# Eight SwiGLU feed-forward phases: nine of eleven down products by a seven-product identity, and gate and up tiles drained one bank at a time

## The chip, the cores and the metric

The kernel runs on one core of one Trainium2 chip. The metric is the device time of one execution in microseconds (us).

## The reference

A float32 model on 256 tokens of width 1024. After two layers of another block (attention, recurrence, MLP, a gated projection) come four layers of the block that the change is about. Each has a feed-forward ahead of its mixer and one behind it, so there are eight; `D_FF_2` is 2816.

```python
def swiglu(x, w_gate_up, w_down):
    g, u = jnp.split(x @ w_gate_up, 2, axis=-1)
    return (jax.nn.silu(g) * u) @ w_down
...
    h = h + 0.5 * swiglu(rms_norm_2(h, norm_ffn1[i]), ffn1_w_gate_up[i], ffn1_w_down[i])
    ...                                  # mixer i: stick, moba, mla, stick
    h = h + 0.5 * swiglu(rms_norm_2(h, norm_ffn2[i]), ffn2_w_gate_up[i], ffn2_w_down[i])
```

## The kernel before

Every weight arrives in 1 MB chunks (128 partitions x 2048 float32) in the order of use. SyncE loads chunk k into one of six `raw` slots as soon as `lo_done` says that the chunk six before has been split. To keep float32 accuracy on float32r products, each chunk is split in two: ScalarE copies it to `w_hi` (L204, `split_hi`), VectorE subtracts to get `w_lo` (L211, `split_lo`); both have three slots, and ScalarE waits until TensorE has used the chunk three before (`chunk_used`). Each product is three matmuls: high by high, low by high, high by low.

A feed-forward phase (`ffn_pe`, `ffn_act`, `ffn_dve`) works on eleven pairs of hidden tiles (`PAIRS_B` = 11; a pair is 256 hidden units). A pair takes a gate chunk, an up chunk and a down chunk. `up` makes two tiles of 128 hidden units from a chunk, each in its own PSUM bank: 8 matmuls of 512 columns (L522) and 8 of 256 (L527). Gate uses banks `tb` 0 and 1, up `tb` 2 and 3. ScalarE copies the banks' low halves out (L664 gate, L674 up), VectorE adds the high halves (L706, L717), scales the gate by the norm's row factors (L475), ScalarE applies SiLU (L668), VectorE multiplies (L724), and the hidden pair is split into `hid` (L678 on ScalarE, L728 on VectorE). `down` then adds the pair's product (256 tokens x 256 hidden x 1024) into the four `acc` banks: 8 blocks of 128 x 128 by 128 x 512, 24 matmuls (L306 to L308). TensorE runs one pair ahead: in a turn it makes the tiles of pair t+1 and then the down product of pair t.

Nothing reorders the work: each engine goes through its own written order and waits on semaphores. A phase begins with the norm (`norm_pe` to `factor_dve`), whose last VectorE result `diag` (L465) goes through a small product (`spread`, L404) and comes back as `rb`. It ends with `residual` (L504), which adds the four `acc` banks into `h`; ahead of the last block of the last down product TensorE transposes finished halves of `h` for the next phase (`flip_lower`, L341), which waits for the second of these additions. One chunk at each phase's end is split by GpSimd (`pool_lo`, L247), as soon as ScalarE has made its high part and all earlier low parts are done.

Of the kernel before, what the change touches and what calls it, by code (L numbers as in the profile page):

```python
# [103 lines left out]
def write(nc, known, stream, x, pT, positions, gains, gains_T, lam_qk, lru_cols, gates, consts, out):  # L104
# [5 lines left out]
    with ctx:  # L110
# [24 lines left out]
        keep_hi = sb("keep_hi", [P, 2, CAUSAL], f32r)  # L135
# [18 lines left out]
        f_act, f_hid, f_gate, f_up, f_bg, f_bu, f_sum = [cut(512 * i, 512) for i in range(7)]  # L154
# [474 lines left out]

        def ffn_pe(pe, f, c, n):  # L630
            base, bg = HT[("ffn", f)], BG[("ffn", f)]
# [5 lines left out]
            def turn(i, first=False):  # L637
                for j in range(2):
                    if not (first and j == 0):
                        pe.wait_ge(hid_p, bg + 1 + j + 2 * i)  # L640
                    up(pe, c + 2 + 3 * j, UP_0, i)
                    if n == BRIDGE + 1 and first and j == 0:
                        spread(pe, n, acc[:, 3, 0:SEQ])
                    pe.wait_ge(hid_v, base + 1 + j + 2 * i)
                    up(pe, c + 3 + 3 * j, UP_1, i)
                    if first and j == 0:
                        pe.wait_ge(*when("rb", n))
                    pe.wait_ge(hid_lo, base + 1 + j + 2 * i)
                    down(pe, c + 4 + 3 * j, j, i, first=first and j == 0)

            turn(0, True)
            repeat(pe, (PAIRS_B - 1) // 2, f == 2 * DEPTH_B - 1, turn, 1)
            pe.wait_ge(hid_lo, base + PAIRS_B)
            down(pe, c + CHUNKS_FFN - 1, (PAIRS_B - 1) % 2, last=True, before_last=flip_lower(pe, n),
                 by_tile=f == 2 * DEPTH_B - 1)

        def ffn_act(act, f, c, n):
            base, bg = HT[("ffn", f)], BG[("ffn", f)]

            def low_gate(k, j, i=0):  # L660
# [1981 lines left out]
```

## Time and profile before

| | us |
|---|---|
| median of 3 runs (2572.96 to 2573.12) | 2573.09 |
| the profiled execution | 2573.08 |
| its span, first to last instruction | 2571.3 |
| TensorE busy | 2558.3 |
| VectorE busy | 1671.1 |
| ScalarE busy | 1399.0 |
| GpSimd busy | 95.2 |
| one steady turn of a feed-forward phase | 16.61 |

The granted TensorE clock is 0.999 over the span. PE is TensorE's matmuls, PEld its weight loads, DVE is VectorE, ACT ScalarE, POOL GpSimd. A matmul's own duration overlaps that of the next; the pace is read from the starts.

### The profile page before, as it was taken

The numbers are of one execution on the slowest core, as the hardware profiler recorded it, in microseconds if no ns is written. First come the engines' busy times: TensorE is split into PE (matmuls) and PEld (weight loads), VectorE is DVE, ScalarE is ACT, GpSimd is POOL, SyncE is SP. The second block draws the span as 40 slices with busy tenths as digits, with TensorE's granted clock in tenths as the row PEclk, the third lists the DMA queues.
The fourth block names the chain that finished last, engine by engine and source line by source line (L and its number), as shares of the span: only waits on it lengthen the run. The fifth ranks groups of instructions, "written<-read, shape, count | busy, mean of one in ns | idle before, by whom it ended". The sixth has DMA issues, their size and how long they took to land.

```text
span 2571.3 us, 38155 instructions
## 1 busy us (share of the span) xinstructions
PE 2558.3 (99%) x14868; PEld 2226.7 (87%) x14868; DVE 1671.1 (65%) x1794; ACT 1399.0 (54%) x1673; POOL 95.2 (4%) x68
## 2 busy tenths in 40 slices
PE   9999999999999999999999999999999999999998
PEld 9888898888889988888898888888888888898887
DVE  7765687656666666666666766666766666665765
ACT  7644576446545664454466544545654454465544
POOL 4000000001000000000000000000000000000000
PEclk9999999999999999999999999999999999999999
DMA  7455444554555445555543555554345555543551
GB/s 293 146 198 196 167 156 180 189 188 175 210 183 181 146 148 189 186 183 194 193 156 127 197 191 185 185 191 180 130 158 196 182 180 194 190 157 118 193 195 66
DMA packets 63929, 454.37 MB, mean 177 GB/s; under 512 B 7136, under 2 KB 7392, under 8 KB 9424
## 3 DMA queue, kind: packets, MB, share of 16 engines
q1 hardware_dynamic: 62496, 449.34, 48.5%
q0 software_dynamic: 896, 3.05, 0.3%
q8 instruction: 78, 1.28, 0.2%
q10 hardware_dynamic: 432, 0.48, 0.1%
q14 instruction: 27, 0.22, 0.0%
HBM read 451.79 MB, written 1.05 MB: 176 GB/s over the span
## 4 chain that ended last, share of the span: by engine, by line
PE 97%; DVE 1%; ACT 1%; DMA 0%; issue 0%; SPq 0%; ACTq 0%; DVEq 0%
PE tb L522 28%; PE tb L527 15%; PE acc L306 10%; PE acc L307 10%; PE acc L308 10%; PE acc L272 3%; PE acc L274 2%; PE acc L275 2%; PE acc L522 1%; PE acc L949 1%; PE acc L951 1%; PE tb L341 1%; PE acc L950 1%; PE acc L1049 1%; PE acc L1050 1%; PE acc L1051 1%
## 5 line engine op out<-in xcount | busy, mean ns | idle before, releaser
L211 DVE TENSOR_TENSOR w_lo<-raw,w_hi 128x2048 fp32r<-128x2048 f32 x415 | 952.5, 2298 | 291.3 <-ACT w_hi L204 290.7
L204 ACT ACTIVATE w_hi<-raw 128x2048 fp32r<-128x2048 f32 x424 | 810.4, 1913 | 308.8 <-PE acc L308 275.1
L522 PE MATMUL tb<-xT,w_hi 128*128 128x512 f32 x3168 | 792.1, 392 | 0.0
L522 PEld LDWEIGHTS tb<-xT,w_hi 128*128 128x128 f32 x3168 | 576.4, 189 | 108.5 <-DVE big L717 0.3
L527 PEld LDWEIGHTS tb<-xT,w_lo 128*128 128x128 f32 x3168 | 432.1, 190 | 31.0
L527 PE MATMUL tb<-xT,w_lo 128*128 128x256 f32 x3168 | 441.7, 282 | 0.0
L306 PE MATMUL acc<-w_hi,cat 128*128 128x512 f32 x1024 | 402.6, 393 | 0.0
L307 PE MATMUL acc<-w_hi,cat 128*128 128x512 f32 x1024 | 399.8, 390 | 0.0
L308 PE MATMUL acc<-w_lo,cat 128*128 128x512 f32 x1024 | 398.7, 389 | 0.0
L308 PEld LDWEIGHTS acc<-w_lo,cat 128*128 128x128 f32 x1024 | 192.3, 188 | 41.1
L306 PEld LDWEIGHTS acc<-w_hi,cat 128*128 128x128 f32 x1024 | 192.7, 188 | 38.8 <-DVE cat L728 2.7
L307 PEld LDWEIGHTS acc<-w_hi,cat 128*128 128x128 f32 x1024 | 192.8, 188 | 34.9
L664 ACT ACTIVATE big<-tb 128x512 f32<-128x512 f32 x80 | 47.7, 596 | 263.7 <-PE tb L527 263.7
L674 ACT ACTIVATE big<-tb 128x512 f32<-128x512 f32 x88 | 52.7, 599 | 214.8 <-PE tb L527 214.8
L272 PE MATMUL acc<-xT,w_hi 128*128 128x256 f32 x560 | 165.0, 295 | 0.4 <-DVE big L1138 0.4
L274 PE MATMUL acc<-xT,w_hi 128*128 128x256 f32 x560 | 158.3, 283 | 0.0
L275 PE MATMUL acc<-xT,w_lo 128*128 128x256 f32 x560 | 158.2, 282 | 0.0
L706 DVE TENSOR_TENSOR big<-tb,big 128x512 f32<-128x512 f32 x80 | 55.3, 691 | 142.7 <-ACT big L664 142.7
L717 DVE TENSOR_TENSOR big<-tb,big 128x512 f32<-128x512 f32 x88 | 60.8, 691 | 114.4 <-ACT big L674 114.4
L247 POOL TENSOR_TENSOR w_lo<-raw,w_hi 128x2048 fp32r<-128x2048 f32 x9 | 41.5, 4607 | 1987.7 <-ACT w_hi L204 1987.7
L272 PEld LDWEIGHTS acc<-xT,w_hi 128*128 128x128 f32 x560 | 107.0, 191 | 3.8 <-issue 1.4
L274 PEld LDWEIGHTS acc<-xT,w_hi 128*128 128x128 f32 x560 | 107.2, 191 | 1.6 <-issue 1.4
(364 smaller groups left out, 2985.1 us busy)
## 6 DMA issues: line engine op xcount, KB each, us to landing
raw<-in_stream SPq DMA_DIRECT2D x425, 1024.0 KB, 4.8
h<-in_x SPq DMA_DIRECT2D x4, 256.0 KB, 5.2
raw<-in_stream SPq DMA_DIRECT2D x2, 512.0 KB, 6.4
xn<-in_gates POOLq DMA_DIRECT2D x2, 512.0 KB, 6.7
gain<-in_gains POOLq DMA_DIRECT2D x2, 512.0 KB, 5.3
cst<-in_consts SPq DMA_DIRECT2D x1, 768.0 KB, 16.3
big<-in_pT POOLq DMA_DIRECT2D x2, 256.0 KB, 5.5
out<-xn SPq DMA_DIRECT2D x1, 512.0 KB, 2.7
```

What stands on the lines that cost most here:

```text
L204: act.activation(w_hi[:, k % SPLIT, :], raw[:, k % RAW, :], ACT.Copy).then_inc(hi_done, 1)
L211: dve.tensor_tensor(w_lo[:, k % SPLIT, :], raw[:, k % RAW, :], w_hi[:, k % SPLIT, :], ALU.subtract).then_inc(lo_done, 1)
L272: pe.matmul(dst(f), hi, src[:, kt, 0, :], start=kt == 0 and (after is None or f == 0), stop=False, skip_group_check=after is not None)
L274: pe.matmul(dst(f), hi, src[:, kt, 1, :], start=False, stop=False, skip_group_check=after is not None)
L275: last = pe.matmul(dst(f), lo, src[:, kt, 0, :], start=False, stop=kt == kts - 1, skip_group_check=after is not None)
L306: pe.matmul(dst(t, nn), a_hi, b_hi, start=start and kt == 0, stop=False)
L307: pe.matmul(dst(t, nn), a_lo, b_hi, start=False, stop=False)
L308: last = pe.matmul(dst(t, nn), a_hi, b_lo, start=False, stop=stop and kt == kts - 1)
L522: return pe.matmul(bank, w_hi[:, c % SPLIT, at:at + P], xT[:, kt, :, :].rearrange("p a t -> p (a t)"), start=first, stop=last)
L527: return pe.matmul(bank[:, 0:SEQ], w_lo[:, c % SPLIT, at:at + P], xT[:, kt, 0, :], start=False, stop=last)
L706: dve.tensor_tensor(two(f_sum), up_part(k or None, 0, 0), two(f_bg), ALU.add).then_inc(hid_p, 1)
L717: dve.tensor_tensor(two(f_up), up_part(k, 1, 0), two(f_bu), ALU.add).then_inc(hid_v, 1)
```

## The change

Nine of a phase's eleven down products are made by Strassen's identity. The pair's hidden matrix is four blocks of 128 x 128, the down chunk four of 128 x 512; instead of eight block products there are seven, of sums of blocks. Four sums of hidden blocks (`s_1` to `s_4`) are made by GpSimd in `ffn_pool`, four of weight blocks (`mix`) by VectorE from `raw` (`first_mixes`, `other_mixes`); both sets are split into high and low as well (ScalarE L788 and L791, VectorE L907 to L910 and L863). The seven products gather in seven banks. Six stay in PSUM for all nine pairs. The seventh shares bank `tb` 2 with the gate and up tiles and is added into SBUF (`apart`) each turn. So gate and up tiles have two banks, `tb` 2 and 3: each tile's bank must be drained (ScalarE L767, VectorE L842, 256 columns each) before the tile after next may start; `tile_free` is that wait. After the ninth pair the seven sums are copied out (`part_out`), combined (`join`) and added into `h` (`give`); the last two pairs use `down` as before. The stream of chunks is unchanged, and so are all other phases.

```diff
+        f_eight = cut(512, 8, P)
+        mix = cut(4096, CH)
+        parted = [cut(6144 + 512 * i, 512) for i in range(8)]
...
+        SEVEN, TILED = PAIRS_B - 2, PAIRS_B - 1
...
+        A_11, A_22, A_12, S_1, S_2, S_3, S_4 = range(7)
+        B_11, B_22, B_21 = 1, 2, 3
+        T_1, T_3, T_2, T_4 = range(4)
+        SEVEN_OF = [(A_12, "raw", B_21), (A_11, "raw", B_11), (S_4, "raw", B_22), (A_22, "mix", T_4),
+                    (S_1, "mix", T_1), (S_2, "mix", T_2), (S_3, "mix", T_3)]
+        SEVEN_BANK = [tb[:, 2, :], acc[:, 0, :], acc[:, 1, :], acc[:, 2, :], acc[:, 3, :], tb[:, 0, :], tb[:, 1, :]]
+        apart = parted[0]
...
+        def tile_free(eng, f, t, gate, u, i):
+            if WIDE_GATE if gate else WIDE_UP:
+                eng.wait_ge(tile_sum, WIDE * (TILED * f + t) + (0 if gate else 2 * WIDE_GATE) + 1 + u + 2 * WIDE * i)
...
+        def seven_products(pe, f, c, t, i=0, first=False, last=False):
+            s = c % SPLIT
+            pe.wait_ge(lo_done, c + 1 + RAW * i)
+            for m, (a, of, b) in enumerate(SEVEN_OF):
+                if m == 0:
+                    tile_free(pe, f, t, False, 0, i)
+                if m == 3:
+                    pe.wait_ge(mixes_lo, SEVEN * f + 1 + t + 2 * i)
+                if first and m == 5:
+                    pe.wait_ge(up_sum, f + 1)
+                a_hi, a_lo = [hid_seven[part][:, a * P:(a + 1) * P] for part in range(2)]
+                part = slice(512 * b, 512 * b + 512)
+                b_hi, b_lo = (w_hi[:, s, part], w_lo[:, s, part]) if of == "raw" else (mix_hi[:, part], mix_lo(b, s))
+                pe.matmul(SEVEN_BANK[m], a_hi, b_hi, start=first or m == 0, stop=False)
+                pe.matmul(SEVEN_BANK[m], a_lo, b_hi, start=False, stop=False)
+                ins = pe.matmul(SEVEN_BANK[m], a_hi, b_lo, start=False, stop=last or m == 0)
+                if m == 0:
+                    ins.then_inc(apart_done, 1)
+            ins.then_inc(chunk_used, 1)
...
+        def tiles(pe, c, i, wide_, free):
+            pe.wait_ge(hi_done, c + 1 + RAW * i)
+            s = c % SPLIT
+            for u in range(2):
+                free(u)
+                for kt in range(KT):
...
+                        up_high(pe, c, tile_bank(u), u, kt, kt == 0, False)
...
+                if u == 0:
+                    pe.wait_ge(lo_done, c + 1 + RAW * i)
+                for kt in range(KT):
+                    last = up_low(pe, c, tile_bank(u), u, kt, kt == KT - 1)
+                last.then_inc(chunk_used if u else tile_done, 1)
...
-            up(pe, c + 1, UP_1)
+            up(pe, c + 1, UP_0)
...
+            ups(0, 0, first=True)
+            pe.wait_ge(*when("rb", n))
+            products(0, 0, first=True)
+            ups(1, 0)
+            products(1, 0)
...
+            products(0, i, last=True)
+            ups(1, i)
+            pe.wait_ge(hid_l, PAIRS_B * f + SEVEN + 1)
+            pe.wait_ge(*when("parted", (f, 6)))
+            down(pe, c + 4 + 3 * SEVEN, 0, first=True)
+            pe.wait_ge(hid_l, PAIRS_B * f + PAIRS_B)
+            down(pe, c + CHUNKS_FFN - 1, 1, last=True, before_last=flip_lower(pe, n), by_tile=f == 2 * DEPTH_B - 1)
...
+            def part_out(m):
+                act.activation(parted[m], SEVEN_BANK[m], ACT.Copy).then_inc(*sig("parted", (f, m)))
+            def turn(t, i, first=False):
+                k = c + 4 + 3 * t
+                if first:
+                    tile(t, True, 0, i)
+                act.wait_ge(raw_full[k % RAW], 16 * (k // RAW + 1) + 16 * i)
+                act.wait_ge(chunk_used, k - SPLIT + 1 + RAW * i)
+                act.activation(w_hi[:, k % SPLIT, 512:CH], raw[:, k % RAW, 512:CH], ACT.Copy).then_inc(hi_done, 1)
+                act.wait_ge(mixes, SEVEN * f + 1 + t + 2 * i)
+                act.activation(mix_hi, mix, ACT.Copy).then_inc(mixes_hi, 1)
+                tile(t, True, 1 if first else 0, i)
+                act.wait_ge(sums, SEVEN * f + 1 + t + 2 * i)
+                act.activation(hid_seven[0], f_seven, ACT.Copy).then_inc(hid_h, 1)
+                if not first:
+                    tile(t, True, 1, i)
+                split_hi(act, c, 2 + 3 * t + SPLIT, i)
+                gate(t + 1, i)
+                tile(t, False, 0, i)
+                tile(t, False, 1, i)
+                split_hi(act, c, 3 + 3 * t + SPLIT, i)
...
+            low(0, f_bg, up_part(None, 0, 1))
             split_hi(act, c, SPLIT)
-            low_up(0, 1)
-            split_hi(act, c, 1 + SPLIT)
+            low(1, f_bu, up_part(0, 0, 1))
             spread_act(act, n, "ffn")
             gate(0)
+            turn(0, 0, first=True)
...
+            hidden_plain(SEVEN, 0)
+            for m in range(1, 4):
+                part_out(m)
+            tile(1, True, 0, i)
+            for m in range(4, 7):
+                part_out(m)
+            tile(1, True, 1, i)
+            split_hi(act, c, 2 + 3 + SPLIT, i)
+            gate(2, i)
+            tile(1, False, 0, i)
+            tile(1, False, 1, i)
+            split_hi(act, c, 3 + 3 + SPLIT, i)
+            hidden_plain(SEVEN + 1, 1)
+            split_hi(act, c, 4 + 3 + SPLIT, i)
...
+            def first_mixes(t, i=0):
+                k, r = raw_of(t)
+                dve.wait_ge(raw_full[k % RAW], 16 * (k // RAW + 1) + 16 * i)
+                if t or f:
+                    dve.wait_ge(mixes_lo, SEVEN * f + t + 2 * i)
+                dve.tensor_tensor(mix[:, 0:1024].rearrange("p (b e) -> p b e", b=2),
+                                  raw[:, k % RAW, 0:512].unsqueeze(1).to_broadcast([P, 2, 512]), r[:, 1:3, :],
+                                  ALU.subtract).then_inc(mix_1, 1)
+            def other_mixes(t, i=0):
+                k, r = raw_of(t)
+                dve.wait_ge(mix_1, SEVEN * f + 1 + t + 2 * i)
+                dve.tensor_tensor(mix[:, 1024:1536], r[:, 2, :], mix[:, 0:512], ALU.subtract).then_inc(mix_2, 1)
+                dve.wait_ge(mix_2, SEVEN * f + 1 + t + 2 * i)
+                dve.tensor_tensor(mix[:, 1536:2048], r[:, 3, :], mix[:, 1024:1536], ALU.subtract).then_inc(mixes, 1)
+            def apart_add(t, i=0):
+                dve.wait_ge(apart_done, SEVEN * f + 1 + t + 2 * i)
+                if t == 0 and isinstance(i, int) and i == 0:
+                    dve.tensor_copy(apart, SEVEN_BANK[0]).then_inc(apart_out, 1)
+                else:
+                    dve.wait_ge(apart_out, SEVEN * f + t + 2 * i)
+                    dve.tensor_tensor(apart, SEVEN_BANK[0], apart, ALU.add).then_inc(apart_out, 1)
+            def turn(t, i, first=False, last=False):
+                k, r = raw_of(t)
+                s = k % SPLIT
+                if first:
+                    tile(t, True, 0, i)
+                dve.wait_ge(hi_done, k + 1 + RAW * i)
+                dve.tensor_tensor(w_lo[:, s, 512:CH], raw[:, k % RAW, 512:CH], w_hi[:, s, 512:CH],
+                                  ALU.subtract).then_inc(lo_done, 1)
+                dve.wait_ge(mixes_hi, SEVEN * f + 1 + t + 2 * i)
+                dve.tensor_tensor(keep_mix[:, :], mix[:, 0:1024], mix_hi[:, 0:1024], ALU.subtract)
+                tile(t, True, 1 if first else 0, i)
+                dve.tensor_tensor(mix_lo(T_2, s), mix[:, 1024:1536], mix_hi[:, 1024:1536], ALU.subtract)
+                dve.tensor_tensor(mix_lo(T_4, s), mix[:, 1536:2048], mix_hi[:, 1536:2048], ALU.subtract).then_inc(mixes_lo, 1)
+                if not first:
+                    tile(t, True, 1, i)
+                hidden_lo(t, i)
+                gate(t + 1, i)
+                split_lo(dve, c, 2 + 3 * t + SPLIT, i)
+                tile(t, False, 0, i)
+                if not last:
+                    first_mixes(t + 1, i)
+                tile(t, False, 1, i)
+                hidden(t + 1, i)
+                apart_add(t, i)
+                if not last:
+                    other_mixes(t + 1, i)
+                split_lo(dve, c, 3 + 3 * t + SPLIT, i)
+            first_mixes(0)
+            other_mixes(0)
+            sum_(0, f_sum, f_bg, up_part(None, 0, 0), gate_sum)
+            split_lo(dve, c, SPLIT)
+            sum_(1, f_up, f_bu, up_part(0, 0, 0), up_sum)
+            gate(0)
...
+            def give(t, nn, of, c_):
+                hv = h[:, t, nn * 512:(nn + 1) * 512]
+                dve.wait_ge(*when("own", ("parted", f, of)))
+                return dve.scalar_tensor_tensor(hv, c_, row_scale[:, t:t + 1], hv, ALU.mult, ALU.add)
+            tile(1, True, 0, i)
+            dve.wait_ge(*when("parted", (f, 6)))
+            dve.wait_ge(apart_out, SEVEN * f + SEVEN)
+            join("c11", p_2, p_1, p_2)
+            join("u2", p_6, p_1, p_6)
+            tile(1, True, 1, i)
+            gate(2, i)
+            join("u4", u_4, p_6, p_5, ["u2"])
+            join("u3", p_7, p_6, p_7)
+            split_lo(dve, c, 2 + 3 + SPLIT, i)
+            tile(1, False, 0, i)
+            join("c12", p_3, u_4, p_3, ["u4"])
+            join("c21", p_4, p_7, p_4, ["u3"])
+            join("c22", p_5, p_7, p_5)
+            give(1, 1, "c11", p_2)
+            tile(1, False, 1, i)
+            hidden(2, i)
+            split_lo(dve, c, 3 + 3 + SPLIT, i)
+            hidden_lo_plain(SEVEN + 1, 1)
+            give(1, 0, "c12", p_3)
+            give(0, 1, "c21", p_4)
+            own("h", give(0, 0, "c22", p_5))
...
+        def ffn_pool(pool, f):
+            with pool.Fori(0, SEVEN) as i:
+                b_21, b_11, b_22, b_12, s_1, s_2, s_3, s_4 = [f_eight[:, b, :] for b in range(8)]
+                pool.wait_ge(hid_f, PAIRS_B * f + 1 + i)
+                pool.tensor_tensor(s_1, b_21, b_22, ALU.add).then_inc(sum_1, 1)
+                pool.tensor_tensor(s_3, b_21, b_11, ALU.subtract).then_inc(sum_3, 1)
+                pool.wait_ge(sum_1, SEVEN * f + 1 + i)
+                pool.tensor_tensor(s_2, s_1, b_11, ALU.subtract).then_inc(sum_2, 1)
+                pool.wait_ge(sum_2, SEVEN * f + 1 + i)
+                pool.wait_ge(sum_3, SEVEN * f + 1 + i)
+                pool.tensor_tensor(s_4, b_12, s_2, ALU.subtract).then_inc(sums, 1)
...
+                if kind == "ffn":
+                    ffn_pool(pool, l)
                 if kind == "ffn" and l != 2 * DEPTH_B - 1:
                     pool_lo(pool, c + CHUNKS_FFN - 2 + SPLIT)
```

In the order of instructions, names ahead of `<-` are written, those behind it read; `big` holds the feed-forward's scratch tensors, `small` the norm's factors, `x8` is a repeat. First VectorE in a turn of a feed-forward phase. Before:

```order
L706 TENSOR_TENSOR big<-tb,big 128x512 [waits hid_b,chunk_used]
L475 TENSOR_TENSOR big<-big,rb_diag 128x512 [waits hid_g,hid_p]
L211 TENSOR_TENSOR w_lo<-raw,w_hi 128x2048 [waits hi_done]
L717 TENSOR_TENSOR big<-tb,big 128x512 [waits hid_b,chunk_used]
L724 TENSOR_TENSOR big<-big 128x512 [waits hid_lo,hid_g,hid_v]
L211 TENSOR_TENSOR w_lo<-raw,w_hi 128x2048 [waits hi_done]
L728 TENSOR_TENSOR cat<-big,cat 128x2x256 [waits hid_hi]
L211 TENSOR_TENSOR w_lo<-raw,w_hi 128x2048 [waits hi_done]
```

And the same engine's turn with the change, from the down chunk's low part on (the last rows, three more additions, the other mixes and a last L215, follow below them in the diff's `turn`):

```order
L904 TENSOR_TENSOR w_lo<-raw,w_hi 128x1536 [waits hi_done]
L907 TENSOR_TENSOR keep_mix<-big,cat 128x1024 [waits mixes_hi]
L842 TENSOR_TENSOR big<-tb,big 128x256 [waits gate_in,tile_out]
L909 TENSOR_TENSOR w_lo<-big,cat 128x512
L910 TENSOR_TENSOR w_hi<-big,cat 128x512
L842 TENSOR_TENSOR big<-tb,big 128x256 [waits gate_in,tile_out]
L863 TENSOR_TENSOR cat<-big,cat 128x896 [waits hid_h]
L479 TENSOR_TENSOR big<-big,rb_diag 128x512 [waits gated,tile_sum]
L215 TENSOR_TENSOR w_lo<-raw,w_hi 128x2048 [waits hi_done]
L842 TENSOR_TENSOR big<-tb,big 128x256 [waits hid_f,tile_out]
L879 TENSOR_TENSOR big<-raw 128x1024 [waits mixes_lo,raw_full2]
```

Eight operations of a turn have become seventeen. Next TensorE in a phase's first turn with the change, from `spread` to the first of the seven products:

```order
L408 MATMUL acc<-rb_diag,cst 128x256 [waits diag]
L526 MATMUL tb<-xT,w_hi 128x512 x8
L531 MATMUL tb<-xT,w_lo 128x256 x8
L526 MATMUL tb<-xT,w_hi 128x512 [waits tile_sum,hi_done]
L526 MATMUL tb<-xT,w_hi 128x512 x7
L531 MATMUL tb<-xT,w_lo 128x256 [waits lo_done]
L531 MATMUL tb<-xT,w_lo 128x256 x7
L526 MATMUL tb<-xT,w_hi 128x512 [waits tile_sum]
L526 MATMUL tb<-xT,w_hi 128x512 x7
L531 MATMUL tb<-xT,w_lo 128x256 x8
L674 MATMUL tb<-w_hi,cat 128x512 [waits lo_done,tile_sum,hid_l,rb]
```

The waits for `tile_sum` are new; before, the first down block waited for `lo_done`, `hid_lo` and `rb`. Last VectorE at a phase's end, from the next phase's chunk (L215) to the first addition of `residual` (L508). Before, L728 was followed by L504 at once:

```order
L859 TENSOR_TENSOR big<-big 128x512 [waits gated,hid_l,tile_sum]
L215 TENSOR_TENSOR w_lo<-raw,w_hi 128x2048 [waits hi_done]
L867 TENSOR_TENSOR cat<-big,cat 128x2x256 [waits hid_h]
L959 SCALAR_TENSOR_TENSOR h<-big,small,h 128x512 [waits own] x3
L508 SCALAR_TENSOR_TENSOR h<-acc,small,h 128x512 [waits acc_done,own]
```

The next phase's L215 now stands between the last hidden pair and its low part, and three of the four `give` between that low part and `residual`.

## Rows read from the trace of the kernel before

**Rows 1.** The page's first part: busy time, share of the span, instructions.

```profile
PE 2558.3 (99%) x14868; PEld 2226.7 (87%) x14868; DVE 1671.1 (65%) x1794; ACT 1399.0 (54%) x1673; POOL 95.2 (4%) x68
```

**Rows 2.** Chain of waits, one steady turn: start, length, engine and line.

```profile
703.93 1.81 PE tb L522 x8
...
715.08 0.23 PE acc L306
...
720.54 1.59 PE tb L522 x7
```

**Rows 3.** Groups by form: count, busy us and mean ns, idle before.

```profile
L211 DVE TENSOR_TENSOR w_lo<-raw,w_hi 128x2048 fp32r<-128x2048 f32 x415 | 952.5, 2298 | 291.3 <-ACT w_hi L204 290.7 <-DVE small L454 0.5
L706 DVE TENSOR_TENSOR big<-tb,big 128x512 f32<-128x512 f32 x80 | 55.3, 691 | 142.7 <-ACT big L664 142.7
L2139 DVE TENSOR_TENSOR big<-rb_diag,ropeA 128x256 f32<-128x256 f32 x2 | 0.8, 418 | 0.0
L204 ACT ACTIVATE w_hi<-raw 128x2048 fp32r<-128x2048 f32 x424 | 810.4, 1913 | 308.8 <-PE acc L308 275.1 <-PE acc L951 24.2 <-PE acc L275 5.7
L399 ACT ACTIVATE rb_diag<-acc 128x256 f32<-128x256 f32 x8 | 3.0, 373 | 1.0 <-PE acc L404 1.0
```

**Rows 4.** Timeline of VectorE and ScalarE in that turn: start, duration.

```profile
703.97 1.92 ACT L204 ACTIVATE w_hi<-raw 128x2048 fp32r<-128x2048 f32 x1 [2.55 <-PE acc L308]
...
710.24 0.69 DVE L706 TENSOR_TENSOR big<-tb,big 128x512 f32<-128x512 f32 x1 [2.03 <-ACT big L664]
711.06 0.69 DVE L475 TENSOR_TENSOR big<-big,rb_diag 128x512 f32<-128x512 f32 x1
...
717.63 2.29 DVE L211 TENSOR_TENSOR w_lo<-raw,w_hi 128x2048 fp32r<-128x2048 f32 x1 [0.30 <-ACT w_hi L204]
719.84 0.69 DVE L728 TENSOR_TENSOR cat<-big,cat 128x512 fp32r<-128x512 f32 x1
```

**Rows 5.** A phase's beginning (the eighth): VectorE's timeline, then the chain.

```profile
2389.15 0.49 DVE L465 TENSOR_SCALAR rb_diag<-cst,small 128x128 f32<-128x128 f32 x2
...
2391.81 1.85 PE tb L522 x8
...
2402.99 0.23 PE acc L306
```

**Rows 6.** Timeline where TensorE waits for VectorE and goes on.

```profile
623.05 0.88 DVE L423 SCALAR_TENSOR_TENSOR xT<-tb,gain_T,xT 128x256 fp32r<-128x256 f32 x2 [0.48 <-ACT xT L368]
624.07 0.47 PE L522 MATMUL acc<-xT,w_hi 128*128 128x512 f32 x1 [0.32 <-DVE xT L423]
624.38 0.28 PE L527 MATMUL acc<-xT,w_lo 128*128 128x256 f32 x1
```

**Rows 7.** Timelines of GpSimd beside VectorE operations with both inputs in SBUF.

```profile
627.76 2.43 POOL L2356 TENSOR_TENSOR xn<-h,gain 128x1024 f32<-128x1024 f32 x1
628.84 3.49 DVE L211 TENSOR_TENSOR w_lo<-raw,w_hi 128x2048 fp32r<-128x2048 f32 x1
...
35.05 0.53 POOL L2237 TENSOR_TENSOR big<-big 128x128 f32<-128x128 f32 x1
35.17 1.20 DVE L2070 SCALAR_TENSOR_TENSOR big<-big,lru_par 128x256 f32<-128x256 f32 x2
...
333.12 2.96 DVE L2070 SCALAR_TENSOR_TENSOR big<-big,lru_par 128x256 f32<-128x256 f32 x6
```

**Rows 8.** A phase's end: GpSimd and VectorE, then the chain.

```profile
805.64 4.61 POOL L247 TENSOR_TENSOR w_lo<-raw,w_hi 128x2048 fp32r<-128x2048 f32 x1 [175.46 <-ACT w_hi L204]
...
806.62 0.75 DVE L504 SCALAR_TENSOR_TENSOR h<-acc,small,h 128x512 f32<-128x512 f32 x1 [0.61 <-PE acc L308]
...
807.95 0.87 PE tb L341 x8
```

**Rows 9.** Windows: busy us of each engine, PEclk, DMA share, GB/s.

```profile
703.93:770.38 66.45, 66.45 (x354) 57.34 (x353) 40.99 (x32) 31.02 (x28) 0.00 (x0) 1.00 0.54 189
2560.00:2571.00 11.00, 3.41 (x16) 2.48 (x14) 4.84 (x15) 4.52 (x12) 5.45 (x4) 0.76 0.25 96
```

More of the change, by code:

```diff
@@ new lines, in write, with mix_lo @@
+        SEVEN_BANK = [tb[:, 2, :], acc[:, 0, :], acc[:, 1, :], acc[:, 2, :], acc[:, 3, :], tb[:, 0, :], tb[:, 1, :]]
+        apart = parted[0]
+        hid_seven = [cat_flat[:, 7 * P * part:7 * P * (part + 1)] for part in range(2)]
+        f_seven = f_eight[:, 1:8, :].rearrange("p b t -> p (b t)")
+        mix_hi = cat_flat[:, CH:2 * CH]
+        def mix_lo(b, s):
+            if b in (T_1, T_3):
+                return keep_mix[:, 512 * b:512 * b + 512]
+            return (w_lo if b == T_2 else w_hi)[:, s, 0:512]
@@ new lines, in ups, with gate_free, up_free @@
+            def ups(t, i, first=False):
+                def gate_free(u):
+                    if first:
+                        if u and n == BRIDGE + 1:
+                            spread(pe, n, acc[:, 3, 0:SEQ])
+                    elif u == 0:
+                        pe.wait_ge(apart_out, SEVEN * f + t + 2 * i)
+                    else:
+                        tile_free(pe, f, t - 1, False, 1, i)
+                def up_free(u):
+                    tile_free(pe, f, t, True, u, i)
+                tiles(pe, c + 2 + 3 * t, i, WIDE_GATE, gate_free)
+                tiles(pe, c + 3 + 3 * t, i, WIDE_UP, up_free)
@@ new lines, in products @@
+            def products(t, i, first=False, last=False):
+                pe.wait_ge(hid_l, PAIRS_B * f + 1 + t + 2 * i)
+                seven_products(pe, f, c + 4 + 3 * t, t, i, first, last)
+            ups(0, 0, first=True)
[3 more added lines that the diff above has]
+            products(1, 0)
+            with pe.Fori(1, SEVEN // 2) as i:
+                for j in range(2):
+                    ups(j, i)
+                    products(j, i)
@@ new lines, in ffn_act @@
+            turn(0, 0, first=True)
+            turn(1, 0)
+            with act.Fori(1, SEVEN // 2) as i:
+                for j in range(2):
+                    turn(j, i)
+            i = SEVEN // 2
+            turn(0, i)
+            split_hi(act, c, 4 + SPLIT, i)
+            hidden_plain(SEVEN, 0)
[5 more added lines that the diff above has]
+            tile(1, True, 1, i)
@@ L740, in ffn_dve @@
                     dve.tensor_scalar(h[:, t, :], xn[:, t, :], first_rstd[:, t:t + 1], None, ALU.mult)
-            def turn(i):
+            turn(1, 0)
+            with dve.Fori(1, SEVEN // 2) as i:
                 for j in range(2):
-                    gate_sum(j + 1, 2 + 3 * j, i)
-                    gate(j + 1, i)
-                    split_lo(dve, c, 2 + 3 * j + SPLIT, i)
-                    up_sum(j + 1, 3 + 3 * j, i)
-                    hidden(j + 1, i)
-                    split_lo(dve, c, 3 + 3 * j + SPLIT, i)
-                    hidden_lo(j + 1, i)
-                    if j == 0 or not (isinstance(i, int) and i == LAST_TURN):
-                        split_lo(dve, c, 4 + 3 * j + SPLIT, i)
@@ L754, in ffn_dve, with own, join @@
-            LAST_TURN = (PAIRS_B - 1) // 2 - 1
-            repeat(dve, LAST_TURN + 1, True, turn)
+                    turn(j, i)
+            i = SEVEN // 2
+            turn(0, i, last=True)
+            split_lo(dve, c, 4 + SPLIT, i)
+            hidden_lo_plain(SEVEN, 0)
+            p_2, p_1, p_3, p_4, p_5, p_6, p_7, u_4 = parted
+            def own(key, ins):
+                ins.then_inc(*sig("own", ("parted", f, key)))
+            def join(key, to, a, b, of=()):
+                for w in of:
+                    dve.wait_ge(*when("own", ("parted", f, w)))
+                own(key, dve.tensor_tensor(to, a, b, ALU.add))
```

175 lines of the change are left out of this document (88 added, 87 removed).

## The prediction

> **What bounds the kernel now.** The page's first part says it at once: TensorE is busy 99% of the span, VectorE 65%, ScalarE 54% [rows 1]. Such shares are averages, so I read the chain of waits in a steady turn next. It is TensorE throughout: 720.54 - 703.93 = 16.61 us, of which tiles take 715.08 - 703.93 = 11.15 and the down product's 24 matmuls 720.54 - 715.08 = 5.46, 0.2275 each [rows 2]. Nothing waits there, and four turns show a clock of 1.00 and no TensorE idle [rows 9]. So a matmul taken away is time saved as long as TensorE never waits. VectorE worked 10.25 of 16.61 us (40.99 over four turns, [rows 9]); what it has left is what the change spends.
>
> The durations [rows 3]: VectorE 418 ns for 256 columns, 691 for 512, 2298 for 2048, so by a straight line 1090 for 896, 1226 for 1024, 1760 for 1536. ScalarE 373 for 256 (from PSUM), 1913 for 2048, so 923 for 896 and 1473 for 1536. An operation whose waits are met is issued 0.08 before the last one's end (717.63 + 2.29 = 719.92, next start 719.84), one that needs the last one's result 0.12 after it (710.24 + 0.69 = 710.93, next 711.06), and ScalarE starts 0.04 after TensorE's last use of a chunk (703.97) [rows 4].
>
> **Removed.** Seven block products for eight: 3 matmuls x 0.2275 = 0.68 us a turn, 72 turns (8 phases x 9): **-49.2 us**.
>
> **Added in a steady turn.** TensorE would need 11.15 + 4.78 = 15.93. VectorE's seventeen operations are 2 of 2048 columns, 1 of 1536, 2 of 1024, 1 of 896, 7 of 512 and 4 of 256 (17 in all): 4.60 + 1.76 + 2.45 + 1.09 + 4.84 + 1.67 = 16.41; less 0.08 x 17 and plus 0.2 for each of two that need the one ahead (`hidden`, the second of `other_mixes`) it is 15.45. Laid out from the turn's start on TensorE: ScalarE's high part 0.04 to 1.52, the mixes' high part to 3.33; VectorE's `keep_mix` starts at 3.36, the first gate tile is added at 4.92 (wanted at 5.58), the first up tile at 10.70 (wanted at 11.15), the last low part ends at 17.15, which is 1.22 in the next turn (wanted at 1.55). Each fits, by 0.3 to 0.7 us. ScalarE has 4 us to spare.
>
> GpSimd is what this leaves out. [Rows 7] show that it and VectorE do not run side by side where both read SBUF. GpSimd's L2356 ran until 630.19, and VectorE's `w_lo`, issued at 628.84, took 3.49 instead of 2.29: it waited 1.20. A 128-column GpSimd addition at 35.05 stretched two 256-column VectorE operations to 1.20, where six alone take 2.96 (0.99 for two): about 0.2. `ffn_pool` issues four such additions, 0.53 each, from `hidden` at 12.97 on, and behind `hidden` and `apart_add` VectorE has only operations with both inputs in SBUF: both `other_mixes`, a `w_lo`, the next `w_lo`. Three of GpSimd's four come between those, 0.2 to 0.4 each, together 0.6 to 1.2. With 15.45 VectorE then needs 16.05 to 16.65, against TensorE's 15.93. Bounds 0 (hidden in the slack) and 0.7 a turn; I take 0.2, near the low end, as some of the hold falls into gaps of VectorE: 64 turns (second to ninth pair) x 0.2 = **+12.8** (0 to 45).
>
> The Trainium skill (SBUF — State Buffer, Who interferes with whom) says that a VectorE instruction with two SBUF inputs contends with a GpSimd instruction that reads SBUF, and that the second to start is blocked for the whole of the first. By that rule the 0.53 of each addition would be the price, 1.6 a turn, and the steady turns would cost about 1 us each; on the 2 us operation the trace agrees (1.20 of the 1.35 left), on the 128-column one it shows less.
>
> **Phase beginning.** Count from the first gate tile (2391.81 in the eighth phase; it was followed by the down product at 2402.99, 11.18 later, without a stall). `diag` ended at 2389.15 + 0.49 = 2389.64, 2.17 before [rows 5]. Now VectorE makes all mixes first, -2.25 to 0.44; then `sum_`, `w_lo` 0.97 to 3.26, `sum_`, `gate` to 4.48; SiLU (0.59 by the line) to 5.10; `hidden` to 5.83; first gate tile added at 6.17 (TensorE wanted the bank at 5.59). ScalarE, freed at 5.10: tile, `w_hi` to 6.76, mixes' high part to 8.57. VectorE: `w_lo` to 8.55, `keep_mix` 8.60 to 9.83, second gate tile 10.17 (wanted 8.4), two mix low parts to 11.39, `hidden_lo` 12.40, `gate` 13.01, `w_lo` 15.22, first up tile 15.56. GpSimd's four additions fall beside `w_lo` and `keep_mix`: 0.5 more. TensorE restarts 0.2 after VectorE (end 623.93, start 624.07, next start 0.31 on instead of 0.23, [rows 6]): the first of seven products at about 16.2 instead of 11.18. **5.0 x 8 = +40** (4.3 to 5.7 each).
>
> **Phase end.** In the last turn (0 is its first gate tile) VectorE does: `w_lo` 1.98 to 4.28, low part of pair ten, gate tile 5.22, then waits for the sixth copied sum (5.75; ScalarE copies six banks between), and from there almost without a pause sixteen operations: additions, tiles, `gate`, two `w_lo`. `hidden` ends at 15.5, next phase's `w_lo` at 17.73, low part of the last pair at 18.34. TensorE is ready for it at 11.15 + 5.46 = 16.61: 1.73 plus 0.2. **1.9 x 8 = +15.2** (1.0 to 2.9 each).
>
> Behind it stand three `give`, 0.75 each like L504 [rows 8], issued at 18.26, 18.93, 19.60, both inputs in SBUF. And GpSimd's `pool_lo` is due just then: it started at 805.64, 0.07 behind ScalarE's high part, which follows the use of the chunk ahead (here 16.61 + 0.04 + 1.92 = 18.57), and the low part before it (17.73). So it asks at 18.64, in the first `give`, gets the port at 18.93 and holds it 4.5 us (4.61 long, [rows 8]). The second `give` waits to 23.4, `residual` starts at 24.8, its second addition ends at 26.3. TensorE wants that for `flip_lower` 18 matmuls after 18.54, at 22.6: a new wait of **3.7 us in seven phases (the last has no `pool_lo`): +25.9**. Bounds: 0 if the `give` come first, 8 if the hold catches the last pair's low part.
>
> In the first phase two copies (L740) follow turn one: +1.
>
> **Sum** against the profiled execution, 2573.08 (0.01 under the median): -49.2 + 12.8 + 40 + 15.2 + 25.9 + 1 = +45.7, so **2619 us**.
>
> **The rivals.**
> *A, the forecast: VectorE and GpSimd give back more than was saved.* Chance 0.5, 2597 to 2645.
> *B, no collision at the phase's end and free steady turns.* GpSimd's 128-column additions held VectorE only 0.2 in the trace, and a `pool_lo` never met such an operation there. Without 25.9, 12.8 and the 0.5 at the beginning (4): 2576. It decides at one point: whether the second `give` starts before 18.64. Chance 0.2, 2570 to 2584; half of it within 0.2%.
> *C, faster: the edges cost half.* If the mixes' two chains at the beginning overlapped what waits anyway (P at 13.5 instead of 16.2) and the last pair's low part came in time, the edges cost 22 instead of 55, with nothing for GpSimd: 2573 - 49 + 22 + 1 = 2547; with half of GpSimd's, 2566. For it speaks that TensorE's 0.68 are certain; against it that every term is one row's duration times a count. Chance 0.1.
> *D, VectorE bounds every turn.* At 16.65 and with a restart (0.2) at each missed wait a turn takes 16.8: +0.9 x 64 = 58 for 12.8: 2664. Chance 0.15.
> *E, the clock.* By the terms above TensorE, now busy 99% [rows 1], gets eight pauses of 2 to 3 us and seven of 3.7. In the last 11 us, where it is busy 3.41, the granted clock averages 0.76, so it does fall to the lower level after idling [rows 9]. Three us of products at half speed after each of seven pauses: +10. Chance 0.05 as a case of its own. The Trainium skill (TensorE: Matmul & The Clock Gate, What's actually happening) has an idle array fall to 1.2 GHz; no steady row here shows it.
>
> **How the numbers follow.** What this kernel's measurement tells from no change is about 0.2%, 5.1 us. Faster by more than that: C and a tail of B, 0.1. Within: most of B, 0.12. Slower: 0.78. Range: from B's lower half to A's end and the first of D, 2573 to 2652; less than 2 in 10 is outside.
>
> **What the changed profile would show.** TensorE idle ahead of the first L674 of each phase, released by VectorE's L842, with two smaller idles ahead; ahead of the last L310 of a phase, released by L867; ahead of L345 (`flip_lower`), released by L508, with a `give` (L959) of over 4 us beside GpSimd's L251. Turns of 15.9 if GpSimd is hidden, 16.1 to 16.7 if not; L215 or L888 with a mean above 2298 and 691. I am wrong if the `give` take 0.75 each, or if TensorE's idle sum stays under 20 us.

## The result, and the profile after the change

The changed kernel takes **2624.09 us** (median of 4 runs, 2620.13 to 2624.84) against 2573.03 for the kernel before on the same chip (4 runs, 2572.86 to 2573.12). The ratio is 1.0195, with a 95% interval of 1.0179 to 1.0212: about 51 us, 2%, slower. The forecast was 2619, +45.7. The profiled execution took 2624.84 with a span of 2623.0; its mean granted clock is 0.992, before 0.999.

The line numbers of the changed kernel are 4 higher than before up to about line 600. So L215 is the VectorE low part (L211 before), L251 GpSimd's, L508 the residual addition (L504), L345 the transposes of `flip_lower` (L341), L526 and L531 the tiles (L522, L527), L310 to L312 the plain down product (L306 to L308). New are L674 to L676, the seven products; L842, VectorE's addition of a tile; L859 `hidden`; L867 the low part of a plain pair; L879, L886 and L888 the mixes; L904 to L910 the low parts of a turn; L959 `give`; L994 to L1000 GpSimd's sums.

The page's first part answers to [rows 1]:

```profile
PE 2539.7 (97%) x14652; PEld 2202.1 (84%) x14652; DVE 2157.3 (82%) x2546; ACT 1562.0 (60%) x1953; POOL 299.7 (11%) x356
```

TensorE has 216 matmuls fewer, as the change says (72 x 3). VectorE has 486 us more to do. TensorE is busy for only 18.6 us less, though 49.2 us of matmuls are gone; the low clock (below) lengthens those that are left. The waits of TensorE (engine, line and what it waited for; total, times, longest) are all on VectorE:

```profile
PE tb L345 <- DVE h L508: 23.6, 7, 3.4
PE tb L674 <- DVE big L842: 19.5, 8, 2.5
PE tb L526 <- DVE big L842: 16.8, 15, 4.9
PE acc L310 <- DVE cat L867: 10.6, 7, 1.5
```

These four lines are 70.5 us, where TensorE of before had scarcely a wait in these phases. They are of two places: the first turn of a phase (L674 and L526, in eight) and its end (L310 and L345, in seven).

**A steady turn.** TensorE's chain from the second turn of the second feed-forward phase on (start, length, line) answers to [rows 2]:

```profile
976.80 1.84 PE tb L526 x8
...
987.98 0.23 PE tb L674
...
992.80 1.39 PE tb L526 x6
```

A turn is 992.80 - 976.80 = 16.00 us, tiles 11.18 and products 4.82. Four such turns, in the columns of [rows 9], then the groups of that stretch by form (count, busy us, mean ns):

```profile
976.80:1040.80 64.00, 64.00 (x342) 55.09 (x341) 62.00 (x69) 38.75 (x40) 10.16 (x16) 1.00 0.54 197
```

The second of these four turns alone, and the one VectorE wait that stands in the first:

```profile
992.80:1008.80 16.00, 16.00 (x87) 13.77 (x86) 15.84 (x18) 9.69 (x10) 2.54 (x4) 1.00 0.55 198
```

```profile
978.42 1.76 DVE L904 TENSOR_TENSOR w_lo<-raw,w_hi 128x1536 fp32r<-128x1536 f32 x1 [1.40 <-ACT w_hi L786]
```

The groups:

```profile
L215 DVE TENSOR_TENSOR w_lo<-raw,w_hi 128x2048 fp32r<-128x2048 f32 x9 | 21.9, 2429 | 0.0
...
L886 DVE TENSOR_TENSOR big<-raw,big 128x512 f32<-128x512 f32 x4 | 4.0, 991 | 0.0
...
L997 POOL TENSOR_TENSOR big<-big 128x128 f32<-128x128 f32 x4 | 3.6, 910 | 0.0
L888 DVE TENSOR_TENSOR big<-raw,big 128x512 f32<-128x512 f32 x4 | 3.3, 834 | 0.1
L1000 POOL TENSOR_TENSOR big<-big 128x128 f32<-128x128 f32 x4 | 3.2, 793 | 0.3
```

TensorE is never idle, at full clock. VectorE works 62.00 of 64.00 us, but that average takes in the 1.40 us wait of the first turn; in each turn behind it VectorE is busy 15.84 of 16.00 us, so it has almost nothing left. GpSimd's hold is there: the timeline of VectorE and GpSimd in that turn (start, duration) shows who meets whom.

```profile
990.15 0.46 POOL L995 TENSOR_TENSOR big<-big 128x128 f32<-128x128 f32 x1
990.16 0.98 DVE L886 TENSOR_TENSOR big<-raw,big 128x512 f32<-128x512 f32 x1
990.56 0.91 POOL L997 TENSOR_TENSOR big<-big 128x128 f32<-128x128 f32 x1
991.18 0.84 DVE L888 TENSOR_TENSOR big<-raw,big 128x512 f32<-128x512 f32 x1
991.55 0.79 POOL L1000 TENSOR_TENSOR big<-big 128x128 f32<-128x128 f32 x1
991.95 2.55 DVE L215 TENSOR_TENSOR w_lo<-raw,w_hi 128x2048 fp32r<-128x2048 f32 x1
```

L886 takes 0.29 more than the 0.69 of its size [rows 3], L888 0.15, L215 0.25: together 0.7 us. At a phase's beginning, where GpSimd does nothing beside them, the same two take 0.69 each:

```profile
953.32 0.69 DVE L886 TENSOR_TENSOR big<-raw,big 128x512 f32<-128x512 f32 x1
954.04 0.69 DVE L888 TENSOR_TENSOR big<-raw,big 128x512 f32<-128x512 f32 x1
```

GpSimd's L997 and L1000 pay as well (0.91 and 0.79 for 0.46). None of it reaches TensorE. This L215, the last of the turn, ends at 994.50, and the tile addition that TensorE needs next (L842, start and duration below) ends at 997.73; TensorE wants its bank at 992.80 + 2 x 2.79 = 998.39, 0.66 later.

```profile
994.42 1.75 DVE L904 TENSOR_TENSOR w_lo<-raw,w_hi 128x1536 fp32r<-128x1536 f32 x1
...
997.31 0.42 DVE L842 TENSOR_TENSOR big<-tb,big 128x256 f32<-128x256 f32 x1
```

**A phase's beginning** (the second; timeline, start and duration, with TensorE's waits in brackets), to be laid beside [rows 5]:

```profile
952.06 1.22 DVE L879 TENSOR_TENSOR big<-raw 128x1024 f32<-128x1024 f32 x1
...
960.67 2.06 PE L526 MATMUL tb<-xT,w_hi 128*128 128x512 f32 x8 [0.76 <-DVE big L842]
...
961.07 1.76 DVE L904 TENSOR_TENSOR w_lo<-raw,w_hi 128x1536 fp32r<-128x1536 f32 x1 [0.55 <-ACT w_hi L786]
961.11 2.05 POOL L997 TENSOR_TENSOR big<-big 128x128 f32<-128x128 f32 x1
...
964.62 2.12 PE L526 MATMUL tb<-xT,w_hi 128*128 128x512 f32 x8 [0.94 <-DVE big L842]
...
967.37 2.29 DVE L215 TENSOR_TENSOR w_lo<-raw,w_hi 128x2048 fp32r<-128x2048 f32 x1
...
969.58 0.42 DVE L842 TENSOR_TENSOR big<-tb,big 128x256 f32<-128x256 f32 x1
...
970.14 0.47 PE L674 MATMUL tb<-w_hi,cat 128*128 128x512 f32 x1 [2.45 <-DVE big L842]
```

The first gate tile started at 953.98, the products at 970.14: 16.16 us, where before it was 953.64 - 942.28 = 11.36. The last and largest wait is for an addition of 0.42 us (L842) that has a low part of 2.29 us (L215) ahead of it on VectorE; TensorE had finished the tile in question 5.9 us before that addition began (its last group, L531, ran from 962.57 for 1.11).

**A phase's end** (the same), to be laid beside [rows 8]:

```profile
1122.29 0.68 DVE L867 TENSOR_TENSOR cat<-big,cat 128x512 fp32r<-128x512 f32 x1
...
1122.89 6.39 DVE L959 SCALAR_TENSOR_TENSOR h<-big,small,h 128x512 f32<-128x512 f32 x3
1123.03 0.50 PE L310 MATMUL acc<-w_hi,cat 128*128 128x512 f32 x1 [1.55 <-DVE cat L867]
...
1123.57 5.16 POOL L251 TENSOR_TENSOR w_lo<-raw,w_hi 128x2048 fp32r<-128x2048 f32 x1 [35.18 <-ACT w_hi L208]
...
1129.32 2.07 DVE L508 SCALAR_TENSOR_TENSOR h<-acc,small,h 128x512 f32<-128x512 f32 x3
1130.78 1.09 PE L345 MATMUL tb<-cst,h 128*128 128x128 f32 x8 [3.38 <-DVE h L508]
```

GpSimd asks at 1123.57 and is done at 1128.73; the three `give` take 6.39 us. The residual follows them, and TensorE waits 3.38 us for it.

**The clock.** Two phase beginnings with the same wait of 2.45 us (the first at 970.14, the second at 1471.38), and the twelve stretches where the granted clock fell, of which the first and two more are shown. Columns as in [rows 9]:

```profile
970.14:976.80 6.66, 6.66 (x22) 5.31 (x23) 6.59 (x7) 0.24 (x1) 2.52 (x4) 0.74 0.45 160
1471.38:1476.46 5.08, 5.08 (x22) 4.18 (x23) 5.01 (x7) 0.24 (x1) 2.54 (x4) 1.00 0.64 210
```

```profile
647.00:651.00 4.00, 3.15 (x8) 2.55 (x9) 3.41 (x4) 3.30 (x3) 3.47 (x4) 0.57 0.49 209
...
971.00:975.00 4.00, 4.00 (x12) 3.11 (x11) 3.93 (x7) 0.00 (x0) 2.52 (x4) 0.57 0.65 250
1132.00:1136.00 4.00, 4.00 (x16) 3.26 (x15) 2.41 (x5) 1.26 (x4) 0.00 (x0) 0.58 0.28 119
```

The same seven products took 6.66 us after the one wait and 5.08 after the other: 1.58 more at the lower level (1.2 for 2.4 GHz). In the chain the matmuls there follow each other at 0.43 us where they otherwise do at 0.23:

```profile
971.07 0.23 PE acc L674
971.30 0.23 PE acc L675
971.53 0.32 PE acc L676
971.85 0.43 PE acc L674
```

Such a stretch begins in each of the seven waits ahead of L345 or just behind it, and so it does at four of the eight waits ahead of L674 (first, second, third and eighth phase), and the twelfth lies in the first phase, around 648, behind a wait of 4.87 us.

### The profile page after: what moved, and what is told of

The parts are those of the page before. It is cut to its first block, busy times and chain, and to the rows that moved or that the text cites. A ratio compares the mean times of both kernels' runs of the same rounds, so it can differ in the third digit from the quotient of the medians.

```text
span 2623.0 us, 39716 instructions
## 1 busy us (share of the span) xinstructions
PE 2539.7 (97%) x14652; PEld 2202.1 (84%) x14652; DVE 2157.3 (82%) x2546; ACT 1562.0 (60%) x1953; POOL 299.7 (11%) x356
## 4 chain that ended last, share of the span: by engine, by line
PE 84%; DVE 9%; ACT 4%; issue 3%; DMA 0%; SPq 0%; DVEq 0%; ACTq 0%
PE tb L526 23%; PE tb L531 12%; PE acc L310 4%; PE acc L311 4%; PE acc L312 4%; PE acc L674 3%; PE acc L676 3%; PE acc L675 3%; PE acc L276 2%; PE acc L278 2%; PE acc L279 2%; PE tb L674 2%; PE tb L675 2%; PE tb L676 2%; DVE h L959 2%
## 5 line engine op out<-in xcount | busy, mean ns | idle before, releaser
L215 DVE TENSOR_TENSOR w_lo<-raw,w_hi 128x2048 fp32r<-128x2048 f32 x343 | 802.9, 2344 | 113.6 <-ACT w_hi L208 112.7
L526 PE MATMUL tb<-xT,w_hi 128*128 128x512 f32 x3168 | 797.5, 394 | 16.8 <-DVE big L842 16.8
L208 ACT ACTIVATE w_hi<-raw 128x2048 fp32r<-128x2048 f32 x352 | 672.3, 1912 | 140.7 <-PE acc L312 85.6
L526 PEld LDWEIGHTS tb<-xT,w_hi 128*128 128x128 f32 x3168 | 577.1, 189 | 130.7 <-issue 11.6
L531 PEld LDWEIGHTS tb<-xT,w_lo 128*128 128x128 f32 x3168 | 432.1, 190 | 31.5
L531 PE MATMUL tb<-xT,w_lo 128*128 128x256 f32 x3168 | 441.5, 282 | 0.0
L767 ACT ACTIVATE big<-tb 128x256 f32<-128x256 f32 x320 | 119.0, 375 | 233.5 <-PE tb L531 233.5
L786 ACT ACTIVATE w_hi<-raw 128x1536 fp32r<-128x1536 f32 x72 | 107.3, 1490 | 193.4 <-PE tb L676 193.4
L310 PE MATMUL acc<-w_hi,cat 128*128 128x512 f32 x448 | 180.6, 403 | 10.7 <-DVE cat L867 10.6
L994 POOL TENSOR_TENSOR big<-big 128x128 f32<-128x128 f32 x72 | 33.3, 462 | 1341.9 <-DVE big L859 1341.9
L311 PE MATMUL acc<-w_hi,cat 128*128 128x512 f32 x448 | 176.9, 395 | 0.0
L312 PE MATMUL acc<-w_lo,cat 128*128 128x512 f32 x448 | 176.5, 394 | 0.0
L842 DVE TENSOR_TENSOR big<-tb,big 128x256 f32<-128x256 f32 x320 | 133.5, 417 | 7.8 <-ACT big L767 7.8
L788 ACT ACTIVATE cat<-big 128x2048 fp32r<-128x2048 f32 x72 | 136.9, 1901 | 0.0
L904 DVE TENSOR_TENSOR w_lo<-raw,w_hi 128x1536 fp32r<-128x1536 f32 x72 | 125.8, 1748 | 8.9 <-ACT w_hi L786 8.8
L251 POOL TENSOR_TENSOR w_lo<-raw,w_hi 128x2048 fp32r<-128x2048 f32 x9 | 45.1, 5011 | 747.2 <-ACT w_hi L208 747.2
L310 PEld LDWEIGHTS acc<-w_hi,cat 128*128 128x128 f32 x448 | 86.2, 192 | 30.0 <-DVE cat L867 14.1
```

Source lines behind the costliest of these rows:

```text
L208: act.activation(w_hi[:, k % SPLIT, :], raw[:, k % RAW, :], ACT.Copy).then_inc(hi_done, 1)
L215: dve.tensor_tensor(w_lo[:, k % SPLIT, :], raw[:, k % RAW, :], w_hi[:, k % SPLIT, :], ALU.subtract).then_inc(lo_done, 1)
L310: pe.matmul(dst(t, nn), a_hi, b_hi, start=start and kt == 0, stop=False)
L311: pe.matmul(dst(t, nn), a_lo, b_hi, start=False, stop=False)
L312: last = pe.matmul(dst(t, nn), a_hi, b_lo, start=False, stop=stop and kt == kts - 1)
L526: return pe.matmul(bank, w_hi[:, c % SPLIT, at:at + P], xT[:, kt, :, :].rearrange("p a t -> p (a t)"), start=first, stop=last)
```

## Where the 51 us are

The start of each part on TensorE, taken in both traces and subtracted, gives for the second phase (T0 and T1: first gate tile of the first and of the second turn; T9: of the last turn; F: the transposes of `flip_lower`):

```
                     before              after               difference
first turn   T0      942.28              953.98
  products           953.64  (11.36)     970.14  (16.16)     +4.80
  to T1              959.11  ( 5.47)     976.64  ( 6.50)     +1.03
8 turns, T9         1092.02 (132.91)    1104.64 (128.00)     -4.91
to F                1112.97  (20.95)    1130.78  (26.14)     +5.19
to the next T0      1127.70  (14.73)    1147.06  (16.28)     +1.55
                                                       sum   +7.66
```

The next phase gives +7.02 by the same rows. Summed over all phases, and sorted by the steps of the prediction, against the predicted sizes (us):

```
                                                       predicted   measured
72 turns with seven products                             -36.4      -43.7
  (8 x -4.91, and -0.55 to T1 in each of 8 phases)
phase beginnings: +33.6 in seven, +8.8 in the first       +41.0      +42.4
phase ends up to F: +5.18 in seven, none in the last      +41.1      +36.3
half-speed stretches: 10.3 behind F in seven phases,        0        +16.5
  4 x 1.55 to T1
sum                                                       +45.7      +51.5
```

The spans differ by 51.7. In the four phases where the clock stayed up the stretch to T1 is -0.55; in the other four it is +0.9 to +1.0. That difference, 1.55, is the clock's term there. The twelfth stretch, at 648 in the first phase, shows no cost of its own: from TensorE's restart behind its first wait to its first product it is 9.47 us there (647.86 to 657.33) and 9.47 in the second phase (960.67 to 970.14), where the clock was up. The 0.94 us wait that stands between them in the second phase is missing in the first, so the slower matmuls ran in time that TensorE would have waited.

## What the two traces tell apart

No kernel beyond the two was run, so each cause below is as well shown as a comparison inside these traces makes it. Three places differ in one thing only, or nearly so.

**With and without GpSimd at a phase's end.** The last feed-forward phase has no `pool_lo` (and no next chunk to split, see below); the three `give` are the same. Its timeline:

```profile
2609.01 0.69 DVE L867 TENSOR_TENSOR cat<-big,cat 128x512 fp32r<-128x512 f32 x1 [0.70 <-ACT cat L775]
2609.62 2.07 DVE L959 SCALAR_TENSOR_TENSOR h<-big,small,h 128x512 f32<-128x512 f32 x3
```

Three `give` take 2.07 us there and 6.39 beside GpSimd's L251: 4.32 longer. Which of them is held is seen where they stand alone in the timeline of another phase, and the line's own record (duration in ns: minimum, median, maximum, of 32) has a median that is untouched:

```profile
810.74 0.75 DVE L959 SCALAR_TENSOR_TENSOR h<-big,small,h 128x512 f32<-128x512 f32 x1
810.77 5.14 POOL L251 TENSOR_TENSOR w_lo<-raw,w_hi 128x2048 fp32r<-128x2048 f32 x1 [35.20 <-ACT w_hi L208]
811.40 5.06 DVE L959 SCALAR_TENSOR_TENSOR h<-big,small,h 128x512 f32<-128x512 f32 x1
```

```profile
L959 DVE SCALAR_TENSOR_TENSOR h<-big,small,h x32: 742/744/5066, 805.5 to 2610.9; 128x512 f32<-128x512 f32 x32
```

The second `give` starts just ahead of L251 (by 0.01 to 0.06 us in the seven phases) and takes its usual 0.74. L251 takes about 0.5 longer than the 4.60 that it takes where no `give` is near (below), and the third `give` waits for it: 5.06 in each of the seven phases.

```profile
282.48 4.60 POOL L251 TENSOR_TENSOR w_lo<-raw,w_hi 128x2048 fp32r<-128x2048 f32 x1 [235.94 <-ACT w_hi L208]
```

The kernel before ran the same GpSimd operation at the same place beside L504, which has one input in PSUM, and those took 0.75 [rows 8]. So the hold, not VectorE's own load, makes this wait: shown as far as two traces can. What the edit that removes it is worth is not measured: let `pool_lo` of a feed-forward phase wait for the third `give`,

```diff
                 if kind == "ffn" and l != 2 * DEPTH_B - 1:
+                    pool.wait_ge(*when("own", ("parted", l, "h")))
                     pool_lo(pool, c + CHUNKS_FFN - 2 + SPLIT)
```

The waits ahead of L345 are 23.6 us, and 10.3 more of clock follow them; whether the clock would stay up behind the 1.5 us wait that is then left is open.

**With and without the next phase's low part ahead of the last pair.** In the last phase there is no next chunk to split, so the L215 that stands between `hidden` (L859) and the low part of the last pair (L867) is missing. Seven phases wait 1.5 us ahead of L310, the last does not appear in the waits, and its whole end, from T9 on, costs +0.2 us. ScalarE's part of the chain is not what is late in the seven: its high part of that pair (L775) is done at 1120.84, 1.45 before L867 starts. The wait is therefore that L215. The edit would be to write `hidden_lo_plain(SEVEN + 1, 1)` ahead of `split_lo(dve, c, 3 + 3 + SPLIT, i)`; it wasn't tried.

**With and without a fallen clock** behind the same 2.45 us wait: the two windows above. The cost of a fall behind this wait is shown (1.5 to 1.6 us; behind F it is 1.3 to 1.6). What decides whether it falls is not: the wait is the same in both, and so are the two smaller ones ahead of it within 0.03 us (0.76 and 0.94 at 960.67 and 964.62; at the other place 0.73 and 0.94):

```profile
1461.91 2.06 PE L526 MATMUL tb<-xT,w_hi 128*128 128x512 f32 x8 [0.73 <-DVE big L842]
1465.87 2.12 PE L526 MATMUL tb<-xT,w_hi 128*128 128x512 f32 x8 [0.94 <-DVE big L842]
1471.38 0.47 PE L674 MATMUL tb<-w_hi,cat 128*128 128x512 f32 x1 [2.45 <-DVE big L842]
```

That it falls at all because TensorE stood idle rests on place alone: twelve stretches, each beginning in or within 2 us behind one of the waits listed above, none in the 64 steady turns, none in the kernel before until its last microseconds. A test, not made, would fill the wait ahead of L345 with matmuls that nobody reads and see the stretch go.

**The beginning's last wait** has no such pair. That the L842 which TensorE waits for stands behind L215 is in the timeline (967.37 for 2.29 us, then 969.58 for 0.42), and ScalarE's copy for it (L767) was written from 967.95 on, itself behind `gate` and a SiLU. So two engines' orders would have to change: the first turn's addition (and in the same way ScalarE's copy of it) ahead of `gate` and the low part,

```diff
                 hidden_lo(t, i)
+                if first:
+                    tile(t, False, 0, i)
                 gate(t + 1, i)
                 split_lo(dve, c, 2 + 3 * t + SPLIT, i)
-                tile(t, False, 0, i)
+                if not first:
+                    tile(t, False, 0, i)
```

could give back at most the 19.5 us of that line, and 6.2 us of clock. It is argued, not shown. If all three edits gave what their waits cost (23.6 + 10.6 + 19.5) and nothing of the clock, the kernel would be at about 2570, the time of before; only with the clock's 16.5 us behind these waits would it be clearly below. That, too, is a sum and not a measurement.

## Why the prediction came out

The time was 5 us off, but errors of opposite sign stand in it: steady turns and phase ends cost 12.1 less than forecast, the beginnings 1.4 more, and the clock 16.5 that the sum did not have. So the mechanism was largely right, and the closeness of the number is in part luck. By step:

- **The matmuls removed.** 72 x 3 went, as said, at 0.2275 each. A turn's seven products take 4.82 rather than 4.78, its tiles 11.18 rather than 11.15.
- **Steady turns.** Predicted +12.8 (0.2 a turn, bounds 0 to 0.7); measured 16.00 - 15.93 = 0.07 a turn, and it isn't a wait. GpSimd's additions do stretch VectorE's operations, by 0.7 us a turn, the upper bound even, and they use up what VectorE had left: it is busy 15.84 of 16.00 us, and nearly all of the rest is gaps between operations that need each other. Its work with the stretches thus takes about 16.0, as long as TensorE's, where the prediction's 15.45 + 0.7 would be 16.15. The cost to TensorE was mis-sized: the term with its saving is 7.3 us better than forecast. Rival D, in which VectorE bounds every turn, missed narrowly: VectorE keeps pace, and the L842 above comes 0.66 us early in a turn. That more VectorE work in a turn would show up in the time is likely from this, but not shown.
- **The skill's rule there.** By the Trainium skill (SBUF — State Buffer, Who interferes with whom) the second to start is blocked until the first has finished. At L251 the trace agrees: the `give` behind it takes 5.06 us for 0.74. On 128 columns it shows 0.15 to 0.29 of GpSimd's 0.46. It also shows the other direction: L997 at the phase beginning, issued 0.04 behind VectorE's 1.76 us L904, takes 2.05 for 0.46, so it was GpSimd that waited, by 1.6 us, and ScalarE's L791 behind it waited 1.46.
- **Phase beginnings.** Predicted 5.0 each and 1 more in the first, in sum 41.0; measured 4.5 to 5.6 in seven and 8.8 in the first, in sum 42.4. The path was the predicted one, VectorE's L842 ahead of the products with two smaller waits ahead of it (0.45 to 1.57, and 0.94, then 2.45). In the first phase VectorE's factors (L469) end 8.13 us behind the first gate tile, where in the second they end 1.8 ahead of it, and one wait of 4.87 us stands where the others have 0.45 to 1.57; the prediction had put only the two copies there.
- **Phase ends, low part of the last pair.** Predicted 1.9 in eight phases; measured 1.50 to 1.55 in seven. The last phase was overlooked: it has no next chunk, so nothing stands ahead.
- **Phase ends, GpSimd.** The forecast's collision happened, with one step wrong. GpSimd was to ask at 18.64 after the turn's start (measured 1123.57 - 1104.80 = 18.77) and the second `give` was to wait. But the second had begun just before it, and the third was held. Rival B said that all hangs on whether the second `give` starts before GpSimd asks: it did, and the collision came all the same, one `give` later. So that test was the wrong one. The sizes hold: the residual starts at 24.8, measured 24.5; the wait 3.7, measured 3.36 to 3.38 in seven phases. Ends together: 41.1 predicted, 36.3 measured.
- **The clock.** This step failed. The prediction named it as rival E, at +10 with a chance of 0.05, beside the forecast and not in it. It came to 16.5 us: 11 of 12 stretches at 1.3 to 1.6 each. The +10 of rival E was for seven pauses; the phase ends alone gave 10.3, as that said, but the pauses of about 2.4 us ahead of the products bring a fall in half of the phases, which it had nothing for. The mean clock agrees in size: (0.999 - 0.992) x 2623 = 18 us of full speed are missing, part of them while TensorE waited anyway.

So rival E was no case apart from A: as far as place tells, A's waits bring it with them. Without the clock the terms give about 2608, 11 below the forecast; with it about 2625, the profiled time.

## What to carry to other kernels

Where one engine is busy 99% of the time, a change that lets it wait costs more than the wait: add the half-speed stretch that may follow to the pause's price, as part of the same term. Here one followed all seven pauses of 3.4 us and four of eight of about 2.4, and cost about 1.5 us each time. A saving of 0.68 us in each of 72 turns was made almost in full (0.61), and was spent twice over at 15 edges (78.7 us, and 16.5 of clock behind them), so a phase's first and last turns are to be laid out operation by operation before a change in the steady turn is made. GpSimd's low part, 4.6 us long, did no harm here beside residual additions with an input in PSUM (0.75 us), and made one with both inputs in SBUF take 5.06: where work moves from PSUM into SBUF, look at what stood beside it.

## What was not expected of the hardware

- A wait of about 2.4 us ahead of the products comes with the lower clock in four phases and not in four others, though the waits ahead of it are nearly the same (0.76 and 0.94 us in one, 0.73 and 0.94 in another). The run of 2620.13 us has a mean clock of 0.993 against 0.992 in the others, so runs of one kernel may differ in how many stretches they catch (its trace isn't there to count them). The kernel before, which hardly pauses, spreads 0.26 us over its runs, the changed one 4.7.
- GpSimd's 128 x 2048 operation is held too. Seven of its nine take 5.12 to 5.16 us, each issued 0.01 to 0.06 us behind the start of a 0.74 us `give`; the two with no `give` beside them take 4.59 and 4.60, and before all nine took 4.60 to 4.61. The 0.5 us more is most of that `give`.
- Short GpSimd operations hold VectorE for less than their length (0.15 to 0.29 us of 0.46), and one of them waited for nearly all of a VectorE operation (1.6 of 1.76 us).
- The lower clock at 648 cost nothing that shows, because TensorE had a wait ahead of it that the slower matmuls filled.
